# Result rows of a mixture of experts: weighted and added in DRAM by the scatters, one row read back per token

## The chip, the cores and the metric

One core of one Trainium2 chip runs the whole program. The metric is the device time of one execution in microseconds (us). TensorE (PE) multiplies matrices, VectorE (DVE), ScalarE (ACT) and GpSimd (POOL) do elementwise work, SyncE (SP) issues most DMAs, and POOL issues the indirect ones. Sixteen DMA engines carry the transfers of all queues.

## The reference

One layer of a decoder trunk for 520 tokens (512 of a prompt, 8 of running samples), model width 1024, all in float32. A first part (normalization, one input projection, three mixers, one output projection, residual) gives `x2`. The second part, to which the change belongs, is a mixture of 32 experts of which each token takes 4:

```python
h = rms_norm(x2, norm2_g) * (1 + sc2) + sh2
top_v, top_i = lax.top_k(h @ router_w + router_b, 4)
top_w = softmax(top_v)                       # weights of the 4 experts of a token
glu = g * sigmoid(1.702 * g)                 # g = min(x @ w_gate[e] + b_gate[e], 7)
yb  = ((u + 1) * glu) @ w_down[e] + b_down[e]  # u = clip(x @ w_up[e] + b_up[e], -7, 7)
y   = segment_sum(yb * row_w, row_tok)       # weighted sum over a token's 4 rows
out = rms_norm(x2 + g2 * y, final_g)
```

## The kernel before, in words

**Stages.** Up to some 260 us: conditioning vectors, input projection, mixers (a convolution among them, whose operand `stack` is built by sixteen DMAs, eight from SP and eight from POOL), output projection, router. From about 285 to 1262 us: the expert loop. Then the last stage, which combines the experts' rows, normalizes and writes the output.

**The expert loop.** Experts come in a fixed order of ranks (`ORDER`; rank 0 has the most tokens). Each has a width of 64 to 160 rows in blocks of 64 and 32 (`BLOCKS`); 45 blocks are scattered, and the last expert's one block isn't. SP streams the weights: 12 pieces of 1 MB for each expert (gate, up, down; `fetch`, line 524) into 18 buffers; a piece is issued when the one 18 before it has been used (`m_used`). TensorE does, for expert s: gate projection, up projection, turning (transposing) the gathered token rows for s+1, the down projection of s-1, and turning the activations of s. POOL gathers token rows (line 747) and scatters finished blocks (line 759), in one queue in program order; ScalarE copies a finished block out of PSUM into one of five staging buffers (`y_rows`, line 1062), and the semaphore `y_out` of a buffer tells that its scatter has landed. `find_rows` (20 small matmuls behind the first gate projection) turns one-hot tables that VectorE made into the gather and scatter indices.

**Where the rows go.** A scatter writes each row, 1024 values without its weight, to a DRAM place of its own: (token, which of its 4 choices). Tokens fill tiles of 128, so `y_scratch` has 128 x 20 rows. The scatter of the last expert is left out; a scatter of zeros at the loop's start fills its places.

**The last stage.** If there are more rows than the planned blocks hold, extra cycles run first (`extras`; none in these inputs): every engine loads their number and branches over the cycle. The last expert's block stays on chip: TensorE turns the router weights, ScalarE and TensorE make from them a one-hot matrix `pick` that already holds this expert's weights, and `last_y` holds the block and, below it, the bias rows of all experts' down projections. A matmul of the two adds the last expert and all biases to a tile. SP waits until all scatters have landed (line 591), then fetches 4 rows per token: 2 MB for each of four tiles of 128 tokens (line 607), with the residual tile `x2e` (512 KB, line 606) between them, and a small tile for the samples. TensorE adds 0, 2, 3 and 3 of the four rows of tiles 0 to 3 with diagonal weight matrices (line 2178); VectorE adds the others (lines 1649, 1652), multiplies by the gate `g2b` (1653), adds the residual (1654), and, when ScalarE has the sum of squares (1115), scales (1661). Tiles follow one another, `combine(t)` then `finish(t - 1)`. SP writes each tile out.

Of the kernel before, what the change touches and what calls it, by code (L numbers as in the profile page):

```python
# [14 lines left out]
P = 128  # L15
# [12 lines left out]
BY_PE = (0, 2, 3, 3)  # L28
# [78 lines left out]

EARLY, SECOND, HELD, MIDDLE = 3, 7, 11, 15
# [14 lines left out]
def trunk_program(nc, x_prompt, x_sample, state_pool, state_conv, state_lru_conv, state_lru_h, c_prompt, c_sample,  # L123
# [8 lines left out]
    def place(start, *items):  # L132
# [81 lines left out]
    (xsel, xsel2), _ = place(TABLES + 5888, ("xsel", [P, XTRA, E], BF16), ("xsel2", [P, XTRA, E], BF16))  # L214
# [8 lines left out]
    (xrow, raw2, sel, gidx01, gidx, sidx, sunit, qunit, gcur0, scur0, scur1), M2 = place(  # L223
        N0, ("xrow", [P, 2, D], F32), ("raw2", [P, NBUF - 12, CH], F32), ("sel", [P, 64], BF16),
        ("gidx01", [P, 2], I32), ("gidx", [P, COLS], I32), ("sidx", [P, COLS], I32), ("sunit", [P, COLS, 2], I32), ("qunit", [P, 15, 2], I32), ("gcur0", [P, 1], I32),
# [5 lines left out]
    (x2e, acc, pick, last_y, diag, diag_s, x2s, g2s, acc_s, out_s, same, hot_e, hot_col, keys), T0 = place(  # L231
        6 * CH * 4, ("x2e", [P, TT - 1, D], F32), ("acc", [P, 2, D], F32),
        ("pick", [P, 2, TT, P], F32), ("last_y", [P, 2, 512], F32), ("diag", [P, TT - 1, max(BY_PE), P], F32),
        ("diag_s", [NB, K, 32], F32), ("x2s", [P, 256], F32), ("g2s", [P, 256], F32), ("acc_s", [P, 256], F32),
# [3 lines left out]
    (yrow_s,), T2 = place(4 * CH * 4, ("yrow_s", [NB, K, D], F32))  # L238
    (yrow_a,), G1 = place(A0, ("yrow_a", [P, K, D], F32))
    (_, yrow_b), G2 = place(N0, ("xrow_pad", [P, 2, D], F32), ("yrow_b", [P, 3, K, D], F32))  # L240
    assert G2 <= M2
    yrow = (yrow_b[:, 0, :, :], yrow_b[:, 1, :, :], yrow_a[:, :, :], yrow_b[:, 2, :, :])
    (zero_y,), _ = place(B1, ("zero_y", [P, 512], F32))
    assert T0 <= 12 * CH * 4 and T1 <= 4 * CH * 4 and T2 <= 6 * CH * 4 and G1 <= A0 + 16384
# [5 lines left out]
    y_d = nc.dram_tensor("y_scratch", (P * CODES * 2, 512), F32).ap()  # L250

    ctx = ExitStack()
    with ctx:
# [63 lines left out]
        sde_done, diag_done, zero_rows, picked = sem("sde_done"), sem("diag_done"), sem("zero_rows"), sem("picked")  # L317
# [115 lines left out]
        def _(sp):  # L433
# [148 lines left out]
            sp.dma_start(last_y[64:64 + E, 0, :], moe_b_down[0, :, 0:512]).then_inc(bdn_loaded, 16)  # L582
            sp.dma_start(last_y[32:32 + E, 1, :], moe_b_down[0, :, 512:D]).then_inc(bdn_loaded, 16)
# [5 lines left out]
            sp.wait_ge(zero_rows, 16)  # L589
            for b in range(5):  # L590
                sp.wait_ge(y_out[b], n * 16 + 16 * y_uses(b) if b in X_BUFS else 16 * y_uses(b))
            rows_y = y_d.rearrange("(p t j h) d -> p t j (h d)", t=TT, j=K, h=2)
            sp.dma_start(yrow_s[:, :, :], rows_y[0:NB, TT - 1, :, :]).then_inc(fetched[TT - 1], 16)
            for t in range(TT - 1):
                if t == 1:
                    sp.wait_ge(picked, 1)
                    for g4 in range(4):
                        q = slice(32 * g4, 32 * g4 + NB)
                        for dst, src, c in ((x2s, x2_d[SEQ:TOK], 256 * g4), (g2s, mod_d[0:NB], 3 * D + 256 * g4)):
                            sp.dma_start(dst[q, :], src[:, c:c + 256]).then_inc(e_loaded, 16)  # L600
                if t == 2:
                    sp.wait_ge(at_ps, ALL_BLOCKS)
                if t == 3:
                    sp.wait_ge(m_used, n * 12 + (12 * E - 3))
                if t:
                    sp.dma_start(x2e[:, t, :], x2_d[t * P:t * P + P, :]).then_inc(fetched[t], 16)
                sp.dma_start(yrow[t], rows_y[:, t, :, :]).then_inc(fetched[t], 16)
            for g4 in range(4):
                sp.wait_ge(out_ready, 1)
                sp.dma_start(y_sample.rearrange("b s d -> (b s) d")[:, 256 * g4:256 * g4 + 256],  # L610
                             out_s[32 * g4:32 * g4 + NB, :]).then_inc(out_sent, 16)
            for t in range(TT - 1):
                sp.wait_ge(out_ready, t + 2)
                sp.dma_start(y_prompt[0].rearrange("(t p) d -> t p d", p=P)[t], out_t[:, t, :]).then_inc(out_sent, 16)
            sp.wait_ge(out_sent, 16 * (TT + 3))
# [3 lines left out]
        def _(g):  # L619
# [64 lines left out]

            g.wait_ge(z_ps, 1)
# [54 lines left out]
            link(g.memset(zero_y[:, :], 0.0))  # L740

            h2_last, y_last, yq_last = g.to_reg(TOK - 1), g.to_reg(P * CODES * 2 - 1), g.to_reg(P * CODES * 4 - 1)
# [14 lines left out]
            def rows_to(out, index, last, src, done):  # L757

                g.indirect_dma_start(  # L759
                    out=out, out_offset=bass.IndirectOffsetOnAxis(ap=index, axis=0), in_=src,  # L760
                    in_offset=None, bounds_check=last, oob_is_err=False).then_inc(done, 16)

            def scatter(s):

                unit = unit_of(ORDER[s])
                for b, w in enumerate(BLOCKS[WIDTH[s]]):
                    n = blocks_before(s) + b
                    g.wait_ge(y_a, n + 1)
                    if w == 64:
# [15 lines left out]
            at_last = unit_of(ORDER[E - 1])  # L785
            rows_to(y_d, sunit[:, at_last // 2, at_last % 2:at_last % 2 + 1], y_last, zero_y[:, :], zero_rows)
# [8 lines left out]
            def index(dst, src, at_, q):  # L795

                g.tensor_copy(dst[:, :], src).then_inc(cur_done, 1)
                g.wait_ge(cur_done, q * 3 + at_)
                g.sem_inc(cur_set, 1)

            def extra(q):
# [3 lines left out]
                rows_from(xrow[:, 0, :], gcur0[:, 0:1], P, x_rows[0])  # L805
                for b in range(2):
                    g.wait_ge(y_a, q * 2 + (SENT + b + 1))
                    index(scur[b], sunit[:, bass.ds(q + MAIN, 1), b], b + 2, q)
# [10 lines left out]
        def _(act):  # L819
# [196 lines left out]

            def sq2(t, n):
# [37 lines left out]
            def y_rows(s):  # L1055

                act.wait_ge(m_used, down_end(s + 1))
                for b, w in enumerate(BLOCKS[WIDTH[s]]):
                    n = blocks_before(s) + b
# [21 lines left out]
            def extra(q):  # L1081
# [3 lines left out]
                act.wait_ge(m_used, q * 12 + (12 * E + 8))  # L1085
                for b in range(2):
                    act.wait_ge(y_out[X_BUFS[b]], q * 16 + 16 * y_uses(X_BUFS[b]))
                    ac.activation(yst(X_BUFS[b]), bk[2 + b], ACT.Copy).then_inc(y_a, 1)
# [8 lines left out]
            for j in range(K):  # L1097
                ac.activation(diag_s[:, j, :], ident[0:NB, 0:32], ACT.Copy, scale=wts[0:NB, TT - 1, j:j + 1])\
                    .then_inc(diag_done, 1)
            for t in range(TT - 1):  # L1100
                for j in range(BY_PE[t]):
                    ac.activation(diag[:, t, j, :], ident[:, :], ACT.Copy, scale=wts[:, t, j:j + 1]).then_inc(diag_done, 1)

            act.wait_ge(m_used, n * 12 + 12 * E)
            ac.activation(last_y[0:64, 0, :], down_bank(E - 1, 0)[0:64, :], ACT.Copy).then_inc(y_a, 1)

            act.wait_ge(acc_done, 1)
            ac.activation(sq_e[:, 0:256], acc_s[:, :], ACT.Square, accum_out=cols[:, SSQ:SSQ + 1]).then_inc(sde_done, 1)
            act.wait_ge(yb_ps, 3)
            ac.activation(cols[:, RSTD:RSTD + 1], bk[6][:, 256:257], ACT.Sqrt, scale=1.0 / D,  # L1110
                          bias=cols[:, EPS:EPS + 1]).then_inc(sde_done, 1)
            for t in range(TT - 1):
                c1 = SSQ + 1 + t
                act.wait_ge(acc_done, t + 2)
                link(ac.activation(sq_e[:, :], acc[:, t % 2, :], ACT.Square, accum_out=cols[:, c1:c1 + 1]))
                ac.activation(cols[:, RSTD + 1 + t:RSTD + 2 + t], cols[:, c1:c1 + 1], ACT.Sqrt,
                              scale=1.0 / D, bias=cols[:, EPS:EPS + 1]).then_inc(sde_done, 1)
            act.wait_ge(tail_out, 128)
# [3 lines left out]
        def _(dve):  # L1122
# [411 lines left out]
            link(v.scalar_tensor_tensor(idx_f[:, :], found_p, float(CODES), idx_f[:, :], ALU.mult, ALU.add))  # L1534
# [18 lines left out]
            v.tensor_copy(task_i[:, E:E + XTRA], etab[0:1, E:E + XTRA]).then_inc(all_tables, 1)  # L1553

# [24 lines left out]
            for s in range(E):  # L1579
                clipped(up_end(s), [bank_of(U_BANKS, s, b) for b in range(len(BLOCKS[WIDTH[s]]))])  # L1580
# [19 lines left out]
            v.memset(pick[0:32, 1, :, :], 0.0)  # L1600
            v.memset(last_y[0:32, 1, :], 0.0)
# [17 lines left out]
            last.then_inc(picked, 1)  # L1619
            dve.wait_ge(m_used, n * 12 + 12 * E)  # L1620
            v.tensor_copy(last_y[64:P, 1, :], down_bank(E - 1, 0)[64:P, :]).then_inc(y_a, 1)
# [589 lines left out]
```

## Time and profile before

| | us |
|---|---|
| median of 3 runs | 1319.28 |
| lowest, highest | 1318.7, 1319.38 |
| the profiled execution's own time | 1318.33 |
| its span, first to last instruction | 1316.5 |
| TensorE busy | 1234.9 (94%) |
| VectorE busy | 286.8 (22%) |
| ScalarE busy | 193.4 (15%) |
| GpSimd busy | 140.7 (11%) |
| mean DMA rate | 370 GB/s, 486.97 MB |

The page gives busy times by engine, the span in 40 slices of 32.9 us, the DMA queues, the chain of work that ended last, and groups of instructions by line with what ended the idle time before them. Queue q1 carries what SP and ACT issue, q0 what POOL issues. Busy time of a pipelined engine is no sign of a limit by itself, and neither is a share averaged over stages; the rows below are read stage by stage.

### The profile page before, as it was taken

How to read it: one execution, taken by the hardware profiler on the slowest of the kernel's cores; microseconds unless marked ns; L12 is line 12 of the kernel's file. 1: busy time of each engine (PE TensorE's matmuls, PEld its weight loads, DVE VectorE, ACT ScalarE, POOL GpSimd, SP SyncE). 2: the span in 40 equal slices, each digit the busy share in tenths (PEclk: the TensorE clock that was granted, in tenths of full speed). 3: DMA queues.
4: the chain of work that ended last, by engine and by line, in shares of the span. 5: the costliest groups of instructions: out<-in, count | busy, mean ns of one | idle time of the engine just before them, and what ended most of it. 6: DMA issues, size and time to landing. Idle time of an engine off the chain costs nothing.

```text
span 1316.5 us, 19111 instructions
## 1 busy us (share of the span) xinstructions
PE 1234.9 (94%) x8148; PEld 550.7 (42%) x8148; DVE 286.8 (22%) x585; ACT 193.4 (15%) x335; POOL 140.7 (11%) x193
## 2 busy tenths in 40 slices
PE   5889979959999999999999999999999999999976
PEld 2768848833333333333333333333333333333322
DVE  2743872783010001010000000001010010000028
ACT  3515251210000100000000010000001001000021
POOL 2011035411100000000000100000000001000000
PEclk9999979969999999999999999999999999999998
DMA  9647379669999999999999999999999999999995
GB/s 363 193 132 258 96 272 293 235 262 420 420 420 422 420 421 422 408 409 418 409 409 420 421 415 419 422 419 404 418 422 420 421 420 421 422 421 422 422 339 225
DMA packets 92198, 486.97 MB, mean 370 GB/s; under 512 B 13737, under 2 KB 22036, under 8 KB 41398
## 3 DMA queue, kind: packets, MB, share of 16 engines
q1 hardware_dynamic: 82451, 462.04, 87.1%
q0 software_dynamic: 8800, 21.35, 4.4%
q10 hardware_dynamic: 859, 2.32, 0.4%
q8 instruction: 66, 1.08, 0.3%
q14 instruction: 22, 0.18, 0.0%
HBM read 470.78 MB, written 18.04 MB: 371 GB/s over the span
## 4 chain that ended last, share of the span: by engine, by line
PE 70%; DMA 16%; DVE 7%; SPq 3%; issue 1%; ACT 1%; ACTq 0%; DVEq 0%; POOLq 0%
PE psum L2029 54%; DMA raw<-in_moe_w_down 11%; PE psum L1684 4%; SPq L524 3%; DMA raw<-in_moe_w_gate 2%; PE psum L1679 2%; PE psum L1680 2%; PE psum L1681 2%; PE psum L2023 2%; PE psum L1851 1%; DMA cvs<-in_conv_dw 1%; DMA raw<-in_ada_w 1%; PE psum L1747 1%; SPq L489 1%; PE psum L1760 1%
## 5 line engine op out<-in xcount | busy, mean ns | idle before, releaser
L2029 PE MATMUL psum<-raw,aT 128*64 128x512 f32 (+1 forms) x1728 | 305.3, 537 | 9.6 <-DMA raw<-in_moe_w_down 9.4
L2029 PE MATMUL psum<-raw,xb 128*64 128x512 f32 (+1 forms) x1920 | 303.3, 512 | 0.2 <-DMA raw<-in_moe_w_gate 0.2
L2029 PE MATMUL psum<-raw,xa 128*64 128x512 f32 x1280 | 283.2, 593 | 3.6 <-DMA raw<-in_moe_w_up 3.6
L1564 DVE TENSOR_SCALAR act_t<-psum 128x512 f32<-128x512 f32 (+1 forms) x46 | 28.4, 642 | 874.5 <-PE psum L2029 874.5
L2029 PEld LDWEIGHTS psum<-raw,aT 128*64 128x64 f32 (+1 forms) x1728 | 99.8, 129 | 194.9 <-issue 166.8
L2029 PEld LDWEIGHTS psum<-raw,xb 128*64 128x64 f32 (+1 forms) x1920 | 100.6, 126 | 182.7 <-issue 166.7
L2029 PEld LDWEIGHTS psum<-raw,xa 128*64 128x64 f32 x1280 | 89.1, 137 | 177.4 <-issue 160.9
L747 POOL DMA_INDIRECT xrow<-h_scratch,gidx x24 | 26.6, 1109 | 445.1 <-PE psum L1684 417.6
L1047 ACT ACTIVATE glu<-psum 128x512 f32<-128x512 f32 (+1 forms) x46 | 24.2, 559 | 287.5 <-PE psum L2029 287.5
L1679 PE MATMUL psum<-hT_hi,w_hi 128*128 128x260 f32 x208 | 59.5, 286 | 0.0
L1680 PE MATMUL psum<-hT_lo,w_hi 128*128 128x260 f32 x208 | 59.0, 283 | 0.0
L1681 PE MATMUL psum<-hT_hi,w_lo 128*128 128x260 f32 x208 | 58.8, 283 | 0.0
L759 POOL DMA_INDIRECT y_scratch<-yst_a,sunit x22 | 21.9, 995 | 301.6 <-ACT yst_a L1062 266.6
L1062 ACT ACTIVATE yst_a<-psum 128x512 f32<-128x512 f32 (+1 forms) x27 | 14.5, 557 | 214.2 <-PE psum L2029 214.2
L1679 PEld LDWEIGHTS psum<-hT_hi,w_hi 128*128 128x128 f32 x208 | 39.2, 188 | 1.1 <-issue 1.1
L1681 PEld LDWEIGHTS psum<-hT_hi,w_lo 128*128 128x128 f32 x208 | 39.3, 189 | 0.0
L1680 PEld LDWEIGHTS psum<-hT_lo,w_hi 128*128 128x128 f32 x208 | 39.1, 188 | 0.1
L1684 PEld LDWEIGHTS psum<-ident,act_t 128*128 128x128 f32 x168 | 22.5, 208 | 27.6 <-issue 25.8
L1684 PEld LDWEIGHTS psum<-ident,xrow 128*128 128x128 f32 (+2 forms) x192 | 23.5, 198 | 22.9 <-issue 18.6
L759 POOL DMA_INDIRECT y_scratch<-yst_b,sunit x15 | 14.9, 992 | 169.3 <-ACT yst_b L1062 168.1
L2023 PE MATMUL psum<-btab,sel 128*64 128x512 bf16 (+1 forms) x216 | 31.8, 362 | 1.1 <-ACT xb L1072 1.1
L1684 PE MATMUL psum<-ident,xrow 128*128 128x128 f32 (+2 forms) x192 | 27.9, 290 | 4.2 <-DMA xrow<-h_scratch,gidx 4.2
(432 smaller groups left out, 936.1 us busy)
## 6 DMA issues: line engine op xcount, KB each, us to landing
raw<-in_moe_w_gate SPq DMA_DIRECT2D x128, 1024.0 KB, 27.1
raw<-in_moe_w_up SPq DMA_DIRECT2D x128, 1024.0 KB, 27.2
raw<-in_moe_w_down SPq DMA_DIRECT2D x128, 1024.0 KB, 27.4
raw<-in_ada_w SPq DMA_DIRECT2D x24, 1024.0 KB, 7.5
raw<-in_w_in SPq DMA_DIRECT2D x7, 1024.0 KB, 12.6
yrow_b<-y_scratch SPq DMA_DIRECT2D x3, 2048.0 KB, 14.6
x<-in_x_prompt SPq DMA_DIRECT2D x2, 2048.0 KB
raw<-in_w_out SPq DMA_DIRECT2D x4, 1024.0 KB, 12.5
```

The source lines that it names most:

```text
L524: sp.dma_start(buf(slot).rearrange("p (k n) -> p k n", k=2), src).then_inc(m_full[slot], 16)
L747: g.indirect_dma_start(out=out, out_offset=None, in_=h2_d, in_offset=bass.IndirectOffsetOnAxis(ap=index, axis=0), bounds_check=h2_last, oo ...
L759: g.indirect_dma_start(out=out, out_offset=bass.IndirectOffsetOnAxis(ap=index, axis=0), in_=src, in_offset=None, bounds_check=last, oob_is ...
L1047: ac.activation(glu[:, b, 0:bank.shape[1]], bank, ACT.Gelu_apprx_sigmoid).then_inc(glu_done, 1)
L1062: ac.activation(yst(n % Y_BUFS)[:, 0:8 * w], down_bank(s, b), ACT.Copy).then_inc(y_a, 1)
L1564: v.tensor_scalar(act_t[:, b, 0:bank.shape[1]], bank, 8.0, -6.0, ALU.min, ALU.max).then_inc(u_done, 1)
L1679: mm(out, lhi, rhi, start=start, stop=False)
L1680: mm(out, lhi, rlo, start=False, stop=False)
L1681: return mm(out, llo, rhi, start=False, stop=stop)
L1684: return nc.tensor.transpose(out, src, ident[0:rows, 0:rows])
L2023: mm(out[w * g4:w * g4 + w, :], sel[:, 0:w], btab[:, mat, 8 * w * g4:8 * w * g4 + 8 * w], start=True, stop=False)
L2029: last = mm(out[w * g4:w * g4 + w, :], x, weights[:, 8 * w * g4:8 * w * g4 + 8 * w], start=start, stop=stop)
```

## The change

`y_scratch` gets one row per token (520 rows, 2.1 MB) instead of one per token and choice. POOL zeroes it, with one DMA behind its loads of the convolution stack; the zero scatter at the loop's start is gone. Three more one-hot tables and 60 small matmuls (`find_weights`, behind the first up projection) place each row's weight beside its index, exact in three bfloat16 parts. ScalarE multiplies by it as it copies a block out of PSUM, and the scatters are accumulating DMAs (`compute_op` add). A token can be in several blocks, so each scatter waits for the one before it to land.

In the last stage SP loads the gate and norm rows and all four residual tiles while the loop's last blocks run, then eight small loads for the samples, and, when all scatters have landed, one row per token (512 KB for a tile). VectorE multiplies these rows by the gate; the last expert's block and the biases get the gate in `last_y`. TensorE adds the residual with an identity matrix and the last expert's rows into PSUM, and VectorE adds that sum. ScalarE's diagonal matrices are gone. The last tile is finished in two halves. TensorE's branch over the extra cycles is turned round, so that the last stage stands directly behind the branch, and the last expert's weights are made one piece later.

```diff
-    y_d = nc.dram_tensor("y_scratch", (P * CODES * 2, 512), F32).ap()
+    y_d = nc.dram_tensor("y_scratch", (TOK * 2, 512), F32).ap()
 # SP
             sp.wait_ge(m_used, n * 12 + 374)
...
-            sp.dma_start(x2e[:, 0, :], x2_d[0:P, :]).then_inc(e_loaded, 16)
             sp.dma_start(g2b[:, :], mod_d[NB:NC, 3 * D:4 * D].to_broadcast([P, D])).then_inc(e_loaded, 16)
             sp.dma_start(fgb[:, :], final_g.rearrange("(a n) -> a n", a=1).to_broadcast([P, D])).then_inc(e_loaded, 16)
+            for t in range(TT - 1):
+                sp.dma_start(x2e[:, t, :], x2_d[t * P:t * P + P, :]).then_inc(e_loaded, 16)
+            sp.wait_ge(picked, 1)
+            for g4 in range(4):
+                q = slice(32 * g4, 32 * g4 + NB)
+                for dst, src, c in ((x2s, x2_d[SEQ:TOK], 256 * g4), (g2s, mod_d[0:NB], 3 * D + 256 * g4)):
+                    sp.dma_start(dst[q, :], src[:, c:c + 256]).then_inc(e_loaded, 16)
             for b in range(5):
                 sp.wait_ge(y_out[b], n * 16 + 16 * y_uses(b) if b in X_BUFS else 16 * y_uses(b))
...
+                sp.dma_start(yacc[:, t, :], rows_y[t * P:t * P + P, :]).then_inc(fetched[t], 16)
+                if t == 0:
+                    for g4 in range(4):
+                        sp.dma_start(ys4[32 * g4:32 * g4 + NB, :], rows_y[SEQ:TOK, 256 * g4:256 * g4 + 256])\
+                            .then_inc(fetched[TT - 1], 16)
 # POOL
+            g.dma_start(y_d.rearrange("(p a) d -> p a d", a=10), zero_y[0:TOK // 5, :].unsqueeze(1).to_broadcast([TOK // 5, 10, 512]))\
+                .then_inc(zero_rows, 16)
...
-                    in_offset=None, bounds_check=last, oob_is_err=False).then_inc(done, 16)
+                    in_offset=None, bounds_check=last, oob_is_err=False, compute_op=ALU.add).then_inc(done, 16)
...
                     g.wait_ge(y_a, n + 1)
+                    if n:
+                        g.wait_ge(y_out[(n - 1) % Y_BUFS], 16 * ((n - 1) // Y_BUFS + 1))
 # ACT
-                    ac.activation(yst(n % Y_BUFS)[:, 0:8 * w], down_bank(s, b), ACT.Copy).then_inc(y_a, 1)
+                    weight = (wunit if w == 64 else wquart)[:, (unit + b) // 2, at_:at_ + 1]
+                    ac.activation(yst(n % Y_BUFS)[:, 0:8 * w], down_bank(s, b), ACT.Copy, scale=weight).then_inc(y_a, 1)
 # DVE
+            for c in range(3):
+                part = wparts[:, c, :, :].rearrange("p t j -> p (t j)").unsqueeze(2).to_broadcast([P, TT * K, COLS])
+                v.tensor_tensor(key_hot[:, :, c, :] if c < 2 else task_hot[:, :, :], task_hot[:, :, :], part, ALU.mult)\
+                    .then_inc(slots_done, 1)
...
+            dve.wait_ge(bdn_loaded, 32)
+            dve.wait_ge(e_loaded, 16 * (TT + 9))
+            v.tensor_tensor(last_y[64:96, 0, :], last_u[64:96, 0, :], g2b[64:96, 0:512], ALU.mult).then_inc(picked, 1)
...
+            def gated_rows(t):
+                dve.wait_ge(fetched[t], 16)
+                v.tensor_tensor(yacc[:, t, :], yacc[:, t, :], g2b[:, :], ALU.mult).then_inc(rows_done, 1)
+            def add_sum(t):
+                dve.wait_ge(rows_done, t + 1)
+                dve.wait_ge(yb_ps, SUM_AT[t])
+                v.tensor_tensor(two(yacc[:, t, :]), two(yacc[:, t, :]), psum[:, 2 * t:2 * t + 2, :], ALU.add)\
+                    .then_inc(acc_done, 1)
...
+            gated_rows(0)
+            gated_rows(1)
+            add_sum(0)
             combine_samples()
+            gated_rows(2)
+            add_sum(1)
+            finish(0)
+            gated_rows(3)
             finish_samples()
+            add_sum(2)
+            finish(1)
+            add_last(3, 0)
+            add_last(3, 1)
+            finish(2)
+            finish(3, 2)
 # PE
+            def find_weights():
+                pe.wait_ge(slots_done, 4)
+                for i in range(TT * K):
+                    for c in range(3):
+                        last = mm(bk[3][:, 2 * COLS:3 * COLS], slot_hot[:, i, :],
+                                  key_hot[:, i, c, :] if c < 2 else task_hot[:, i, :],
+                                  start=(i == 0 and c == 0), stop=(i == TT * K - 1 and c == 2))
+                last.then_inc(idx_ps, 1)
...
+            def residual(t):
+                for h in range(2):
+                    mm(bk[2 * t + h], ident[:, :], x2e[:, t, 512 * h:512 * h + 512], start=True, stop=False)
...
+            n = pe.value_load(task_i[0:1, N_AT:N_AT + 1], min_val=0, max_val=XTRA)
+            with pe.If(n < 1):
+                last_stage(0)
+            with pe.Else():
+                with pe.Fori(0, XTRA) as more:
+                    with pe.If(more < n):
+                        extra(more)
+                last_stage(n)
```

## Rows read from the trace of the kernel before

**Rows 1.** The page's 40 slices: GB/s moved by the DMA engines
```profile
...
GB/s 363 193 132 258 96 272 293 235 262 420 420 420 422 420 421 422 408 409 418 409 409 420 421 415 419 422 419 404 418 422 420 421 420 421 422 421 422 422 339 225
...
```

**Rows 2.** Stretches of the loop: length, busy us by engine, clock, DMA share, GB/s
```profile
...
300.00:330.00 30.00, 28.30 (x258) 11.31 (x256) 9.45 (x25) 2.23 (x5) 3.44 (x3) 1.00 1.01 419
...
700.00:800.00 100.00, 100.00 (x764) 37.59 (x764) 5.25 (x12) 8.83 (x20) 8.59 (x8) 1.00 1.01 419
...
1200.00:1250.00 50.00, 48.66 (x232) 17.31 (x230) 1.57 (x4) 4.45 (x8) 2.95 (x3) 1.00 1.01 421
...
```

**Rows 3.** Line 524 (weight loads), 330 to 360 us: issue to landing
```profile
...
DMA to landing us min/median/max: 9.0/10.2/11.8
```

**Rows 4.** Chain of waits from 1255 us: start us, us, what
```profile
...
1259.33 1.94 PE psum L2029 x8
...
1261.94 4.85 issue
...
1312.20 1.28 DVE out_t L1661
```

**Rows 5.** DMA queues (packets, MB, share) and issues (count, median us to landing)
```profile
...
q0 software_dynamic: 8800, 21.35, 4.4%
...
y_scratch<-yst_a,sunit POOLq DMA_INDIRECT x22, 6.9
...
y_scratch<-yst_b,sunit POOLq DMA_INDIRECT x15, 6.8
...
y_scratch<-yst_a,qunit POOLq DMA_INDIRECT x5, 6.9
...
y_scratch<-yst_b,qunit POOLq DMA_INDIRECT x3, 6.7
...
```

**Rows 6.** A stretch with the convolution stack's loads, columns as in rows 2
```profile
...
80.00:82.00 2.00, 2.00 (x19) 2.00 (x18) 1.37 (x4) 0.00 (x0) 0.00 (x0) 1.00 1.03 260
...
```

**Rows 7.** Chain of waits from 60 to 285 us, before the convolution
```profile
...
80.85 5.15 DMA stack<-a_conv
...
```

**Rows 8.** Timeline, first expert, 262 to 316 us: start us, us, engine, line
```profile
...
291.45 1.16 DVE L1512 TENSOR_TENSOR key_hot<-task_hot,codes 128x960 bf16<-128x960 bf16 x1
...
297.24 1.02 PE L2005 MATMUL psum<-key_hot,slot_hot 128*128 128x96 bf16 x20
...
307.45 0.17 DVE L1553 CAST task_i<-etab 1x24 int32<-1x24 f32 x1
...
309.80 1.13 PE L1684 MATMUL psum<-ident,xrow 96*128 96x96 f32 x8
...
```

**Rows 9.** Line 524, 1244 to 1246 us: duration ns, start; issue to landing
```profile
...
L524 SPq DMA_DIRECT2D raw<-in_moe_w_down x1: 1973/1973/1973, 1242.9 to 1242.9; - x1
...
DMA to landing us min/median/max: 26.9/26.9/26.9
```

**Rows 10.** Tile last_y, whole span: issue to landing of its two loads
```profile
...
DMA to landing us min/median/max: 16.2/19.8/23.5
```

**Rows 11.** Timeline 1240 to 1317 us, three instructions of the last stage
```profile
...
1247.11 1.19 SPq L583 DMA_DIRECT2D last_y<-in_moe_b_down  x1
...
1268.40 0.33 SPq L593 DMA_DIRECT2D yrow_s<-y_scratch  x1
...
1280.94 3.78 PE L2173 MATMUL psum<-last_y,pick 96*128 96x512 f32 x4
...
```

**Rows 12.** Groups of instructions, 1259 to 1317 us: count, busy us, mean ns
```profile
...
L1661 DVE SCALAR_TENSOR_TENSOR out_t<-acc,cols,fgb 128x1024 f32<-128x1024 f32 x4 | 5.1, 1285 | 0.1
L1654 DVE TENSOR_TENSOR acc<-acc,x2e 128x1024 f32<-128x1024 f32 x4 | 4.9, 1226 | 0.1
...
L1649 DVE SCALAR_TENSOR_TENSOR acc<-yrow_b,wts,psum 128x1024 f32<-128x1024 f32 x3 | 3.8, 1281 | 3.0 <-PE psum L2173 2.8
...
L1637 DVE SCALAR_TENSOR_TENSOR out_s<-acc_s,cols,fgb 32x256 f32<-32x256 f32 x4 | 1.9, 477 | 0.1
...
L1621 DVE COPY last_y<-psum 64x512 f32<-64x512 f32 x1 | 0.7, 695 | 2.4 <-PE psum L2029 2.4
...
```

More of the change, by code:

```diff
@@ L607, in _ @@
[L607 to L614, printed above, removed]
@@ L1105, in _ @@
[L1105 to L1112, printed above, removed]
+            act.wait_ge(m_used, n * 12 + 12 * E)
@@ L1113, in _ @@
+            ac.activation(last_u[0:64, 0, :], down_bank(E - 1, 0)[0:64, :], ACT.Copy).then_inc(y_a, 1)
+            act.wait_ge(picked, 5)
+            ac.activation(last_u[64:P, 1, :], down_bank(E - 1, 0)[64:P, :], ACT.Copy).then_inc(y_a, 1)
+            for t in range(TT - 2):
                 c1 = SSQ + 1 + t
[L1114 to L1115 removed]
+                act.wait_ge(acc_done, SDE_ACC[t])
+                if t == 1:
+                    act.wait_ge(sde_done, 2)
+                link(ac.activation(sq_e[:, :], yacc[:, t, :], ACT.Square, accum_out=cols[:, c1:c1 + 1]))
@@ new lines, in _ @@
+            at_end, c1 = yacc[:, TT - 2, :], SSQ + TT - 1
+            act.wait_ge(acc_done, TT)
+            link(ac.activation(sq_e[:, 0:512], at_end[:, 0:512], ACT.Square, accum_out=cols[:, c1:c1 + 1]))
+            link(ac.activation(cols[:, SSQ2:SSQ2 + 1], cols[:, c1:c1 + 1], ACT.Identity, scale=1.0 / D,
+                               bias=cols[:, EPS:EPS + 1]))
+            act.wait_ge(acc_done, TT + 1)
+            link(ac.activation(sq_e[:, 512:D], at_end[:, 512:D], ACT.Square, accum_out=cols[:, SSQ2 + 1:SSQ2 + 2]))
@@ L1118, in _ @@
+            ac.activation(cols[:, RSTD + TT - 1:RSTD + TT], cols[:, SSQ2 + 1:SSQ2 + 2], ACT.Sqrt,
+                          scale=1.0 / D, bias=cols[:, SSQ2:SSQ2 + 1]).then_inc(sde_done, 1)
             act.wait_ge(tail_out, 128)
@@ L2046, in project, with down @@
                     last.then_inc(m_used, 1)
-            def down(outs, widths, slot0, full, at_=0, between=None):
+            def down(outs, widths, slot0, full, at_=0, between=None, between_at=1):
                 for j in range(4):
                     slot = (slot0 + j) % NBUF
-                    if j == 1 and between:
+                    if j == between_at and between:
                         between()
@@ L2130, in extra @@
                 down((bk[2], bk[3]), (64, 64), X_SLOT + 8, full(8))
-            pe.wait_ge(all_tables, 1)
-            n = extras(pe, extra)
-            for t in range(TT):
-                out = bk[0][0:E, t * P:t * P + P] if t < 4 else bk[1][0:E, 0:P]
-                last = turn(out, wfull[:, t, :], P)
-            last.then_inc(WT_ps, 1)
             def last_weights():
@@ L2158, in _ @@
-            for g4 in range(4):
-                h, c = g4 // 2, 256 * (g4 % 2)
-                mm(bk[6][32 * g4:32 * g4 + 32, 0:256], pick[deep[h], h, TT - 1, 0:32], last_y[deep[h], h, c:c + 256],
-                   start=True, stop=False)
-            pe.wait_ge(fetched[TT - 1], 16)
-            for j in range(K):
-                for g4 in range(4):
-                    last = mm(bk[6][32 * g4:32 * g4 + 32, 0:256], diag_s[:, j, :], yrow_s[:, j, 256 * g4:256 * g4 + 256],
-                              start=False, stop=(j == K - 1))
@@ new lines, in residual, with last_rows, last_stage @@
+            def residual(t):
+                for h in range(2):
+                    mm(bk[2 * t + h], ident[:, :], x2e[:, t, 512 * h:512 * h + 512], start=True, stop=False)
+            def last_rows(t):
+                for h in range(2):
+                    last = mm(bk[2 * t + h], pick[deep[h], h, t, :], last_y[deep[h], h, :], start=False, stop=True)
+                    if t == TT - 2 and h == 0:
+                        last.then_inc(yb_ps, 1)
+                last.then_inc(yb_ps, 1)
+            def last_stage(n):
+                for t in range(TT):
+                    out = bk[0][0:E, t * P:t * P + P] if t < 4 else bk[1][0:E, 0:P]
+                    last = turn(out, wfull[:, t, :], P)
+                last.then_inc(WT_ps, 1)
+                pe.wait_ge(y_a, n * 2 + SENT)
+                pe.wait_ge(aT_a, n * 2 + ALL_BLOCKS)
+                c0 = first_chunk(E)
+                down([down_bank(E - 1, 0)], (64,), c0, full_at(c0), 2, last_weights, 2)
+                pe.wait_ge(e_loaded, 16 * (TT + 9))
+                residual(0)
+                pe.wait_ge(picked, 6)
+                residual(2)
+                last_rows(0)
+                pe.wait_ge(bdn_loaded, 32)
+                pe.wait_ge(y_a, n * 2 + (SENT + 2))
+                for g4 in range(4):
+                    h, c = g4 // 2, 256 * (g4 % 2)
+                    last = mm(bk[6][32 * g4:32 * g4 + 32, 0:256], pick[deep[h], h, TT - 1, 0:32], last_u[deep[h], h, c:c + 256],
+                              start=True, stop=True)
+                last.then_inc(yb_ps, 1)
+                residual(1)
+                last_rows(1)
+                pe.wait_ge(sde_done, 2)
+                mm(bk[6][:, 256:257], same[:, :], cols[:, SSQ:SSQ + 1], start=True, stop=True).then_inc(yb_ps, 1)
+                last_rows(2)
+                pe.wait_ge(sde_done, 3)
+                residual(3)
+                last_rows(3)
```

196 lines of the change are left out of this document (100 added, 96 removed).

## The prediction

> **What bounds the kernel now.** I read the page's 40 slices first. From the tenth slice on (296 us) the GB/s row stands at 404 to 422 in every slice but the last two [rows 1]; that stretch is the expert loop, which streams 384 weight pieces of 1 MB. The table by stretches says that both sides look full there: DMA share 1.01 and 419 to 421 GB/s, TensorE busy 94 to 100% [rows 2]. To see which of the two sets the pace I looked at how long a weight piece takes from issue to landing. The loop keeps 18 pieces; where TensorE is furthest behind (330 to 360 us) the shortest time is still 9.0 us [rows 3], nearly four pieces at 0.42 MB/us. So the DMA engines always have work queued, at the start of the loop too, and the stream from about 285 to 1262 us lasts as long as its bytes take. A MB more costs 2.4 us; a little more TensorE or VectorE work costs nothing while the queue holds.
>
> The stage after it comes from the chain of waits: TensorE starts the last weight piece of the last but one expert at 1259.33, then stands 4.85 us with nothing that releases it, and the last VectorE instruction ends at 1313.48 [rows 4]; the span ends at 1316.5, 3.0 us later. That is 57.2 us in which the scattered rows come back (8.5 MB) and VectorE combines them.
>
> **The change, part by part.** *Scatters that add.* There are 22 + 15 + 5 + 3 = 45 of them [rows 5]. What they write is 520 tokens x 4 rows of 4 KB = 8.5 MB, less the last expert's rows (at most 0.26 MB): 8.3 MB. Each byte now also needs the old value of its destination, so another 8.3 MB is read inside the stream. The trace has no accumulating DMA. Lower bound: 0, if an engine reads the old row while it is writing another one. It can't be a gain, since no byte of the loop goes except the 0.26 MB of zeros at its start (0.6 us). Middle: the engines pay for the second read as for any other, 8.3 / 0.42 = 20 us; at the rate of POOL's own queue (21.35 MB in 4.4% of 1316.5 us, 0.369 MB/us [rows 5]) it is 22. Upper bound: read and write one behind the other for each row, twice that, 40. I take 20, because a byte costs the same in the loop whichever queue it is on: with scatters and gathers among the weights the total keeps to about 420 at a share of 1.01.
>
> A rule bears on this price, which no run here shows yet. The Trainium skill, in Collectives: The Full Stack, section "The bandwidth ceiling: the fold count and why AG ≠ RS ≠ AR", says that a DMA that adds needs two source reads where a copy needs one, that both go through the same read side, and that reducing transfers therefore ran at about half the rate of copying ones. By it the sum below keeps its 20 us, and the gain in the last stage is not enough.
>
> *The order of the scatters.* Each now waits for the one before it to land: a median of 6.7 to 6.9 us from issue to landing [rows 5]. Behind that wait in POOL's queue stand the gathers of activation rows. Forty-five scatters in 950 us leave 21 us for each, and a block of three waits for two landings while TensorE has at least a projection to do before it releases the next gather. Cost 0; beyond about 20 us of landing the five staging buffers would fill and the loop would stall.
>
> *Zeroing 2.1 MB early.* POOL issues it behind its eight loads of the convolution stack, near 78.5 us. There the engines are full (share 1.03 [rows 6]), and SyncE's half of that stack lands at 86.0 us as part of the chain [rows 7], with TensorE's convolution behind it. 2.1 MB at the 260 GB/s of that stretch is 8 us of engine time, and two queues share the engines. Less than half of SyncE's MB is left then: 2.5 us late (0 to 5). TensorE's later stages follow that start, so I let it pass through. The new wait of ScalarE for these zeros is met 130 us later: 0.
>
> *Weight tables.* VectorE adds five short instructions and three of 960 elements (1.16 us each) after its last table at 307.6: it ends near 312.3. TensorE, which turned to the next rows at 309.80, waits until then and does 60 small matmuls (20 took 1.02 us): 5.6 us late, with the row turns and all that follows queued behind [rows 8]. The queue depth of 9 us covers it, barely: 0.5 us (0 to 3). Twelve short copies at the second expert, and ScalarE's scale in an instruction that it did anyway: 0.
>
> *The last stage*, on the clock of the old profile. The last weight piece is issued at 1242.9 and lands 26.9 later, 1269.8 [rows 9]. The bias rows of the down projection come behind it; the later of their two loads is issued at 1247.11, and they take up to 23.5: 1270.6 [rows 10, 11]. Now both row broadcasts and all four tiles of the residual follow in SyncE's queue before anything else, 3.1 MB at 0.42, 7.5 us, and eight small loads: 1279. VectorE's first multiplies wait for all of them, and behind that wait stands its whole last stage. In the old kernel three of these tiles came later, between the result rows. From 1279 on: four multiplies for the last expert (two of about 0.6, two of 0.7) to 1281.6; then four gate multiplies of 1.22, three sums from PSUM of 1.28 and two halves of 0.7, three finishes of 1.28 with a short reciprocal (0.2), one in halves (1.5), and the samples (three operations of a quarter of the 1.22 and a little overhead, 0.4 each, and the 1.9 of their final scaling) [rows 12]: 19 us. Add 1 us for gaps and 1.3 for the first sum, which waits for four TensorE matmuls (3.78 for such a group [rows 11]) beside two multiplies. VectorE ends at about 1303.2, the span 3.0 later: 1306. Saved: 10 us.
> The result rows are not late for this. The old fetch started at 1268.40 [rows 11], and 2.1 MB more land by 1284, the last needed at about 1290. The 4.85 us that TensorE stood are covered: its last product can't start before 1269.8. Bounds: if the loads are no limit, TensorE's products (1271.7) and the picks behind them let VectorE start at about 1274: 15 saved. If the last scatter takes 20 us to land, the rows come at 1287 and 5 are saved.
>
> The sum on the old execution's span: 1316.5 + 20 + 2.5 + 0.5 - 10 = 1329.5. Around its span that execution had 1318.33 - 1316.5 = 1.8 us, and it was 0.95 us below the median of the runs, 1319.28. So 1332 as a median.
>
> **Rivals.** *The old rows are read for nothing.* If the read side of the engines has room while they write, the 20 us go and the sum is 1316.5 + 0 + 2.5 + 0.5 - 10, a median of 1312: faster. For it: nothing in the trace shows the two directions of an engine apart. Against: 420 GB/s is not exceeded in any slice of the loop, also in those with scatters. It decides at a price of 7 us; below that the change gains.
> *The old rows are read for part of the price*, 7 to 10 us: 1319 to 1322, at its lower end no change.
> *The add is dearer than a copy*, each row's write waiting for its read, or landings of 20 us that stall the staging buffers: 40 us instead of 20, 1352. For it: scatters are 2 KB pieces, and the wait chain makes every landing count. Against: 45 scatters have 950 us.
>
> **How the numbers follow.** The forecast has a chance of 0.58; with the bounds of its terms combined it spans 1325 to 1340. The free read has 0.22, the part price 0.08, the dearer add 0.12. The range from 1311 to 1347 cuts off about half of the free read and most of the dearer add. A difference of 0.2%, 2.6 us, is about what a measurement of this kernel can tell from none. Faster by more than that: the free read and a little of the part price, 0.24. Within it: 0.09. Slower: 0.67.
>
> **What would show it.** Right: the same 402 MB of weights take about 20 us more between the first expert and the last, at a share of 1.01 but with fewer GB/s (near 410), landings of weights still 27 us, and POOL's queue at a share of 6% instead of 4.4%. VectorE's first multiply of the last stage starts some 9 us after the last weight has landed, and from there to the end it is 27 us. The convolution starts 2 to 3 us later than 86.09. Wrong: the loop keeps its length, or TensorE waits in it for something other than weights; or scatter landings above 20 us with idle DMA slices.

## The result and the profile after

The changed kernel takes 1340.73 us (median of 4 runs, 1335.72 to 1342.03) beside 1319.32 before: 1.0156 times as long, with a 95% interval of 1.0139 to 1.0173. So it is slower by 1.6%, as forecast, and the forecast of 1332 is 9 us short. The profiled execution took 1341.06, with a span of 1339.3 where the old one had 1316.5: 22.8 us more. I put those on the forecast's terms by three marks on TensorE.

| | before | after | longer by |
|---|---|---|---|
| to the first expert's row turn | 281.5 | 293.3 | 11.8 |
| from there to the last down piece of the last but one expert | 977.8 | 999.3 | 21.5 |
| from there to the end | 57.2 | 46.7 | -10.5 |

*The front.* The chain of waits of the changed kernel, before the convolution (start us, us, what); [rows 7] has the line of before:
```profile
...
81.08 3.90 SPq L489
...
85.02 12.39 DMA stack<-a_conv
97.50 15.83 PE psum L1926 x128
...
```
The convolution starts at 97.50 instead of 86.09. SyncE issues the last load of its stack at 85.02 instead of 80.85, and that load takes 12.39 us where it took 5.15. What lies beside that load is in the issues of the changed kernel from 60 to 110 us (count, KB each, median us to landing), and in its stretches (length, busy us by engine, clock, DMA share, GB/s):
```profile
...
y_scratch<-zero_y POOLq DMA_DIRECT2D x1, 2080.0 KB, 18.8
stack<-a_conv SPq DMA_DIRECT2D x8, 135.0 KB, 6.8
...
```
```profile
...
80.00:84.00 4.00, 3.44 (x29) 3.23 (x27) 2.51 (x6) 0.53 (x1) 0.00 (x0) 1.00 0.99 263
84.00:88.00 4.00, 0.00 (x0) 0.00 (x0) 3.64 (x8) 0.08 (x1) 0.00 (x0) 0.96 0.88 218
88.00:92.00 4.00, 0.00 (x0) 0.00 (x0) 2.58 (x9) 0.00 (x0) 0.00 (x0) 0.50 0.86 239
92.00:96.00 4.00, 0.00 (x0) 0.00 (x0) 0.00 (x0) 0.00 (x0) 0.00 (x0) 0.50 0.85 229
...
```
The write of zeros runs from 78.5 to 97.3. TensorE stands from 84 us (0.00 busy in three rows), its granted clock is at the lower of its two levels from 88 us (0.50), and the DMA engines move 218 to 239 GB/s. Two rows from 80 to 88 us, in which both queues have work, show how the engines were shared (queue, packets, MB, share of the engines' time):
```profile
...
q0 software_dynamic: 547, 1.51, 73.2%
q1 hardware_dynamic: 241, 0.41, 20.7%
...
```
GpSimd's queue (q0), with the zeros and the last of its own stack loads in it, takes 73.2% of the engines' time, and SyncE's stack loads (q1) get 20.7%.

*The loop.* The slices of the page, the software queue and the stretches of the changed kernel, beside [rows 1], [rows 5] and [rows 2]:
```profile
...
GB/s 362 185 193 160 157 238 281 240 230 421 399 405 415 410 417 413 400 405 414 398 402 411 413 407 421 404 408 412 414 397 416 416 414 407 412 417 414 416 335 136
...
q0 software_dynamic: 12512, 23.38, 6.9%
...
```
```profile
...
300.00:330.00 30.00, 27.20 (x300) 12.35 (x298) 25.98 (x69) 2.23 (x5) 2.02 (x2) 1.00 1.01 422
700.00:800.00 100.00, 100.00 (x834) 38.62 (x832) 7.81 (x18) 8.75 (x19) 11.97 (x8) 1.00 1.02 410
...
1200.00:1250.00 50.00, 49.94 (x242) 17.39 (x238) 3.23 (x6) 4.20 (x8) 3.10 (x2) 1.00 1.02 412
...
```
Two columns have to be read at once: the share is as full as before (1.02 for 1.01), and the GB/s fell from 419 to 410 where scatters run (and not at 300 to 330 us, ahead of the first, which is issued at 364). The engines are as busy as before and move fewer bytes.

*The last stage.* The chain of waits of the changed kernel from 1280 us, and two lines of VectorE's timeline (start us, us, engine, line), for [rows 4] and [rows 11]:
```profile
...
1292.63 1.96 PE psum L2114 x8
...
1301.20 10.48 DMA g2s<-mod_scratch
...
1311.72 6.05 PE psum L2232 x8
...
```
```profile
...
1311.77 0.68 DVE L1676 TENSOR_TENSOR last_y<-last_u,g2b 32x512 f32<-32x512 f32 x1 [7.69 <-DMA g2s<-mod_scratch]
...
1335.26 1.42 DVE L1728 SCALAR_TENSOR_TENSOR out_t<-yacc,cols,fgb 128x512 f32<-128x512 f32 x2
```
VectorE and TensorE both stand until the last of the small loads has landed, at 1311.7, 8.1 us after the last weights (1303.6). From there to the end it is 27.5 us.

### The profile page after: what moved, and what is told of

It is laid out like the page before. It is cut to its first block, busy times and chain, and to the rows that moved or that the text cites. A ratio compares the mean times of both kernels' runs of the same rounds, so it can differ in the third digit from the quotient of the medians.

```text
span 1339.3 us, 19199 instructions
## 1 busy us (share of the span) xinstructions
PE 1229.6 (92%) x8160; PEld 547.2 (41%) x8160; DVE 285.6 (21%) x605; ACT 195.0 (15%) x327; POOL 167.1 (12%) x193
## 3 DMA queue, kind: packets, MB, share of 16 engines
q0 software_dynamic: 12512, 23.38, 6.9%
HBM read 464.39 MB, written 19.90 MB: 362 GB/s over the span
## 4 chain that ended last, share of the span: by engine, by line
PE 62%; DMA 24%; DVE 7%; SPq 4%; ACT 2%; issue 1%; ACTq 0%; DVEq 0%; POOLq 0%
PE psum L2114 46%; DMA raw<-in_moe_w_down 18%; PE psum L1759 3%; SPq L524 3%; DMA raw<-in_moe_w_gate 2%; PE psum L1754 2%; PE psum L1755 2%; PE psum L1756 2%; PE psum L2108 1%; PE psum L1926 1%; DMA cvs<-in_conv_dw 1%; DMA stack<-a_conv 1%; DMA raw<-in_ada_w 1%; SPq L489 1%; DMA g2s<-mod_scratch 1%
## 5 line engine op out<-in xcount | busy, mean ns | idle before, releaser
L765 POOL DMA_INDIRECT y_scratch<-yst_a,sunit x22 | 34.5, 1570 | 313.1 <-ACT yst_a L1081 290.6
L1062 ACT ACTIVATE glu<-psum 128x512 f32<-128x512 f32 (+1 forms) x46 | 24.2, 559 | 288.3 <-PE psum L2114 288.3
L765 POOL DMA_INDIRECT y_scratch<-yst_b,sunit x15 | 23.5, 1566 | 189.7 <-ACT yst_b L1081 151.1
L1081 ACT ACTIVATE yst_a<-psum,wunit 128x512 f32<-128x512 f32 x22 | 15.0, 686 | 218.9 <-PE psum L2114 218.9
L1759 PE MATMUL psum<-ident,xrow 128*128 128x128 f32 (+2 forms) x192 | 27.9, 290 | 3.8 <-DMA xrow<-h_scratch,gidx 3.8
## 6 DMA issues: line engine op xcount, KB each, us to landing
raw<-in_moe_w_gate SPq DMA_DIRECT2D x128, 1024.0 KB, 27.9
raw<-in_moe_w_down SPq DMA_DIRECT2D x128, 1024.0 KB, 28.9
raw<-in_w_out SPq DMA_DIRECT2D x4, 1024.0 KB, 12.4
```

Source lines behind the costliest of these rows:

```text
L765: g.indirect_dma_start(out=out, out_offset=bass.IndirectOffsetOnAxis(ap=index, axis=0), in_=src, in_offset=None, bounds_check=last, oob_is ...
L1062: ac.activation(glu[:, b, 0:bank.shape[1]], bank, ACT.Gelu_apprx_sigmoid).then_inc(glu_done, 1)
L1759: return nc.tensor.transpose(out, src, ident[0:rows, 0:rows])
```

## The experiments

The theory after this: the adding scatters cost 21 us of DMA time, the early write of zeros 11, the last stage gives 10.5 back, and the three add up. The rivals: the loop is longer by the order of the scatters or the new weight tables; the front by something else than the write; the last stage is set by the last weights and not by the loads behind them.

**Scatters that overwrite (plain).**
```
-  in_offset=None, bounds_check=last, oob_is_err=False, compute_op=ALU.add)
+  in_offset=None, bounds_check=last, oob_is_err=False)
```


> The changed kernel with scatters that overwrite a row in place of adding to it; the sums over a token's rows are left out, all else stays, the order of the scatters too. If the loop's 21.5 us are the second read of the accumulating scatters, the loop from the first expert's row turn to the last expert's down pieces goes back to the length of the kernel before (about 966 us where the changed kernel has 988) and the time is 1318 to 1321. If they come from the order of the scatters or from the weights that the evictions apply, the time stays at 1338 to 1342.

Measured: 1317.62 us (10 runs), 0.9987 of before (0.9976 to 0.9998). Its software queue, its row of bytes read and written in HBM (the chip's DRAM) and a stretch of its loop, and after them the HBM row of the changed kernel:
```profile
...
q0 software_dynamic: 9376, 23.37, 5.0%
...
HBM read 464.39 MB, written 19.90 MB: 367 GB/s over the span
...
700.00:800.00 100.00, 100.00 (x810) 37.79 (x810) 6.72 (x16) 9.80 (x21) 10.01 (x9) 1.00 1.02 419
...
```
```profile
...
HBM read 464.39 MB, written 19.90 MB: 362 GB/s over the span
```
The loop is back at 419 GB/s. Between the marks of the table above it takes 981.7 us, where the changed kernel took 999.3 and the kernel before 977.8. So most of its loss is the add, and not the order of the scatters or the weights, which are still in this kernel; plain_mid and the part on the weight tables, below, come back to the 3.9 us that are left. The page counts the same megabytes for both kernels: the add shows in the queue's share (6.9 for 5.0%) and its packets (12512 for 9376), not in its bytes.

**The order of the scatters alone (before_order).**
```
  g.wait_ge(y_a, n + 1)
+ if n:
+     g.wait_ge(y_out[(n - 1) % Y_BUFS], 16 * ((n - 1) // Y_BUFS + 1))
```


> The kernel before, with one wait more: each scatter is issued when the one before it has landed, as in the changed kernel. If the order is free (a block is evicted every 25 to 30 us and a scatter lands in 7), the time stays at 1317 to 1322. If the order is part of the loop's loss, it is over 1325.

Measured: 1319.31 us (10 runs), 0.9997 (0.9988 to 1.0006). The order is free with plain scatters, which land in 6.0 to 6.8 us (medians) here.

**The zero write alone (before_zero).**
```
+ z_d = nc.dram_tensor("z_scratch", (TOK * 2, 512), F32).ap()
  ...
+ g.dma_start(z_d..., zero_y[0:TOK // 5, ...]).then_inc(zero_rows, 16)   # behind GpSimd's stack loads
```


> The kernel before with one thing added: the early 2 MB zero write, into a scratch of its own. If that write alone is the front's loss, the convolution starts at 97 to 98 us and the time is 1330 to 1332. If it needs something else of the change, the convolution starts at 86 to 89 us and the time is 1319 to 1322.

Measured: 1326.29 us (4 runs), 1.0061 (1.0044 to 1.0078). Its chain of waits:
```profile
...
81.63 11.66 DMA stack<-a_conv
93.38 15.56 PE psum L1857 x128
...
```
The same load is late in the same way with nothing else of the change there: the convolution starts at 93.4 and the first row turn at 288.8 (281.5 before). So the write is the cause, but it took 7 us here (8 by the ratio) and not the 11 that I expected. In three traces of the changed kernel and its variants with the early write the convolution starts at 95.3 to 97.5; in the kernels without it at 86.1 to 88.2. The last load takes about as long in all four kernels with the write (11.7 to 12.4 us); what differs is its issue, at 81.6 here and at 83.0 to 85.0 there. Why SyncE gets to it sooner in the old kernel stays open.

**The zero write 100 us later (zero_late).**
```
- g.dma_start(y_d..., zero_y[0:TOK // 5, ...]).then_inc(zero_rows, 16)   # behind the stack loads
  for n in range(8):
      ...                                                  # a mod_scratch group
+     if n == 3:
+         g.dma_start(y_d..., zero_y[0:TOK // 5, ...]).then_inc(zero_rows, 16)
```


> The changed kernel with the 2 MB zero write moved behind the fourth mod_scratch group of GpSimd, some 100 us later. If the front's 11.8 us are that write's bytes beside the last stack loads, the convolution starts at 86 to 87 us again and the time is 1328 to 1331. If the later start has another cause (GpSimd's fill of the zero tile, TensorE's new instructions), or the write takes the same time from other loads at its new place, the time stays at 1338 to 1342.

Measured: 1337.72 us (4 runs), 1.0141 (1.0123 to 1.016). The convolution starts at 88.2, as the theory says, and the time hardly moves. The chains of waits of this kernel and of the kernel before, near 180 us, say why:
```profile
...
182.42 20.19 DMA raw<-in_ada_w
...
```
```profile
...
179.62 13.10 DMA raw<-in_ada_w
...
```
GpSimd issues the write at 181.0, beside the next load that TensorE waits for, and that one takes 7 us more; the first row turn is at 290.7. So the second case of the expectation came true, and the test was badly placed: I had moved the write to another stretch with a full DMA share (1.06 from 180 to 190 us in the kernel before) without looking at the stretch.

**Both suspects out (plain_late).** The edits of plain and zero_late together.


> The changed kernel with both suspected costs out: scatters that overwrite (the sums over a token's rows are left out) and the late zero write. If the three terms simply add up, what is left is the last stage's gain alone, 10.5 us, and the time is 1307 to 1311. If they overlap (a cost that hides behind the other), it is over 1313.

Measured: 1318.65 us (10 runs), 0.9995 (0.9982 to 1.0008). No better than plain, as far as the interval goes, for the same reason: the convolution starts at 87.0, but the load beside the write takes 19.80 us and the first row turn is at 288.3. That the time is over 1313 is therefore no sign of costs that overlap, as the expectation had put it.

**The zero write in a stretch with room (zero_mid).** As zero_late with `n == 1`; in the kernel before, the DMA share there is 0.40 and 0.25 (130 to 140 and 140 to 150 us).


> The changed kernel with the 2 MB zero write moved behind the second mod_scratch group (about 130 us), ahead of the stretch from 140 to 160 us in which zero_late's DMA engines stand nearly idle (share 0.03 to 0.33). If the write costs only by the loads that it runs beside, it is hidden here: the convolution starts at 86 to 88 us, the first row turn at 282 to 285 us and the time is 1331 to 1334. If the write costs wherever it stands, the first row turn stays at 290 us and the time at 1337 to 1341.

Measured: 1329.61 us (4 runs), 1.0085 (1.007 to 1.01). Its chain of waits and its stretches (columns as above):
```profile
...
81.49 5.69 DMA stack<-a_conv
87.27 15.31 PE psum L1927 x128
...
```
```profile
...
130.00:140.00 10.00, 10.00 (x79) 9.77 (x78) 8.39 (x16) 1.25 (x2) 0.00 (x0) 1.00 0.92 270
140.00:150.00 10.00, 10.00 (x79) 9.77 (x78) 7.77 (x20) 2.67 (x5) 0.00 (x0) 1.00 0.46 138
...
```
The write still takes 16.4 us to land, but TensorE is busy throughout (10.00 of 10.00), and the first row turn is at 282.4: the front's loss is gone. The write costs by the loads that it runs beside.

**The last stage's gain by itself (plain_mid).** The edits of plain and zero_mid together.


> As zero_mid, with scatters that overwrite (the sums over a token's rows are left out). If the write is hidden at its new place, this is the last stage's gain less the weight tables' 3 us, alone: 1310 to 1313. If not, it stays where plain and plain_late are, 1316 to 1320.

Measured: 1308.47 us (4 runs), 0.994 (0.992 to 0.9961): faster than before, by 8 us by the ratio and 9 by the medians. That is about the 10.5 us of the last stage, so the three terms do add up. Beside zero_mid it differs in the add alone, and 1329.61 - 1308.47 = 21.1 us is the add's price (19 by the two ratios). The two kernels start the first row turn at 281.4 and 282.4 and reach the turning of the router weights (`wfull`), behind the loop, at 1260.8 and 1283.8: 22.0 more for the add. From 335 to 1250 us TensorE waits for nothing but weights in either of them, 24.7 us in zero_mid and 9.3 in plain_mid, and ScalarE, which fills the staging buffers, waits for TensorE alone: the add's longer landings hold up neither. Before_branch, below, has 979.8 for the same stretch, plain_mid 979.4, so the weight tables, for which the expectation had taken off 3 us, cost nothing in that execution.

**TensorE's branch turned (before_branch), and the same kernel once more (before_tuned).** In the kernel before, the last stage now stands inside the branch that is taken:
```
- n = extras(pe, extra)
- ...
+ with pe.If(n < 1):
+     last_stage(0)
+ with pe.Else():
+     ...
+     last_stage(n)
```


> The kernel before with TensorE's branch turned, so that the last stage stands inside the branch that is taken, as in the changed kernel. The 4.85 us in which TensorE stands at the end of the loop go. If the last weights, which land later than that, set the end, the time is 1318 to 1320; if the stand is on the path, it is 1314 to 1316.

> The same kernel as before_branch, one look more for its trace: the same 1318 to 1320 or 1314 to 1316.

Measured: 1319.12 us (11 runs), 1.0002 (0.9993 to 1.0011); before_tuned 1319.04 in its one run. TensorE's last down product starts at 1272.6 (1272.1 in before_tuned) instead of 1277.0 and the end does not move. The chain of waits shows what is late next:
```profile
...
1263.59 6.67 DMA y_scratch<-yst_b,sunit
...
1275.45 19.58 DMA yrow_a<-y_scratch
1295.03 0.04 issue
1295.08 5.42 PE psum L2177 x12
...
```
The last scatter lands at 1270.3, and the row reads issued behind it, 2 MB a tile, hold TensorE until 1295. It is these reads that are late next, and not the last weights, which the expectation had named.

**A quarter of the residual loads (short_x2e).**
```
- for t in range(TT - 1):
-     sp.dma_start(x2e[:, t, :], x2_d[t * P:t * P + P, :]).then_inc(e_loaded, 16)
+ sp.dma_start(x2e[:, 0, :], x2_d[0:P, :]).then_inc(e_loaded, 16)
```


> The changed kernel with one of the four residual tiles loaded and used for all four (three quarters of the residual are left out), so 1.5 MB less in the last stage. If these loads and the small ones queued behind them set when the last stage begins to multiply, its 46.7 us shrink by 3 to 5 us and the time is 1335 to 1338. If the last weights or TensorE set it, the time stays at 1339 to 1342.

Measured: 1335.5 us (4 runs), 1.0119 (1.0097 to 1.0141). The chain of waits:
```profile
...
1293.35 1.96 PE psum L2113 x8
...
1301.96 6.40 DMA g2s<-mod_scratch
1308.40 2.94 PE psum L2231 x4
...
```
The small loads land 3.3 us sooner, with the loop ending 0.7 later, and the last stage takes 42.2 us instead of 46.7 (from 1293.35 to the end of the span, which is 1335.5 us long, by chance the same figure as the median). The bytes in SyncE's queue set its start; TensorE's last down product begins at 1305.4 here and at 1305.0 in the changed kernel, so the last weights are not what changed.

**Two tries at a faster kernel before (before_loads, before_small).** Both start from before_branch, with BY_PE = (0, 2, 3, 2): TensorE adds two rows of the last tile instead of three, and VectorE one more. They issue the eight small loads ahead of the wait for the scatters, and before_loads the three later residual tiles too:
```
+ for t in range(1, TT - 1):                       # before_loads alone
+     sp.dma_start(x2e[:, t, :], x2_d[t * P:t * P + P, :]).then_inc(fetched[t], 16)
+ sp.wait_ge(picked, 1)
+ ...                                              # the eight small loads
  for b in range(5):
      sp.wait_ge(y_out[b], ...)
```


> The kernel before with TensorE's branch turned, the three later residual tiles and the eight small sample loads issued ahead of the wait for the scatters (the DMA share is 0.69 to 0.85 there), and TensorE taking two rows of the last tile in place of three. If the bytes of the row reads set the end of the last stage, 3 to 5 us go: 1314 to 1317. If TensorE's and VectorE's work behind the last read sets it, the time stays at 1318 to 1320.

> As before_loads, but the three later residual tiles go back behind the wait for the scatters, so that the first row reads don't queue behind them; the eight small sample loads stay ahead of it. In before_loads VectorE was busy without a break from 1286.5 us to the end. If the start of that work sets the end, it begins some 4 to 8 us earlier (1278 to 1282 us) and the time is 1312 to 1316. If the rows' bytes set it, the time is 1317 to 1320.

Measured: before_loads 1320.48 us (11 runs), 1.0015 (1.0006 to 1.0024); before_small 1319.2 (12 runs), 0.9995 (0.9986 to 1.0005). In VectorE's timeline of before_loads, the first line of its combining and the last:
```profile
...
1286.51 1.28 DVE L1649 SCALAR_TENSOR_TENSOR acc<-yrow_b,wts,psum 128x1024 f32<-128x1024 f32 x1 [2.80 <-PE psum L2172]
...
1315.19 1.28 DVE L1661 SCALAR_TENSOR_TENSOR out_t<-acc,cols,fgb 128x1024 f32<-128x1024 f32 x1
```
The rows are in earlier (the DMA share is 0.62 from 1290 to 1295 us, where before_branch still has 1.01), but the sample rows land behind the residual tiles, and VectorE then works 30 us almost without a break. In before_small it starts at 1281.06, waits for rows and TensorE in between, and ends 0.5 us sooner than in before_branch by the span. Two limits of about the same length seem to lie on each other there, the reads and VectorE's work: taking from one alone gained nothing. No version that computes the whole result beat the kernel before.

## Why the prediction was right in its direction and short in its size

- *What bounds the loop*: right. The share is full before and after, TensorE waits there for weights alone (from 335 us on), and the add came through whole.
- *Scatters that add*, 20 us: 21.1 by zero_mid beside plain_mid (19 by the ratios, 22.0 by the traces). The Trainium skill, in Collectives: The Full Stack, section "The bandwidth ceiling: the fold count and why AG ≠ RS ≠ AR", states for the reductions of collectives that the add needs two source reads. These 19 to 22 us, beside 20 for as many bytes again, agree with that in size. What the engines do in that time these runs don't show: the profile's page counts no second read. The free read (1312), the part price (1319 to 1322) and the dearer add (1352) fall with this number.
- *The order of the scatters*, 0: right (before_order for plain scatters; for adding ones, whose landings take 8.3 to 9.1 us in place of 6.7 to 6.9, by the waits of zero_mid).
- *Zeroing*, 2.5 us (0 to 5): this is the step that failed. It measured 11.8 in the profiled execution, 7.0 alone in the old kernel, and by the changed kernel beside zero_mid 9 (ratios 1.0156 and 1.0085) or 11.1 (medians). My working set 8 us of engine time against the rest of SyncE's stack and took 2.5 of it, because the two queues share the engines and less than half of that stack was left. The trace has SyncE's eight issues stretched from 8.42 to 14.14 us, and the stack is complete only about when the write has landed (97.3, with the convolution at 97.50; in the other kernels with the early write the convolution starts 2.4 to 4.8 us ahead of that landing). From 80 to 88 us GpSimd's queue moved 1.51 MB and SyncE's 0.41, nearly four fifths to one fifth: the share that SyncE's loads kept is what the working had too high. GpSimd's queue had more packets as well, 547 beside 241, so turns of one packet each, with both queues always ready, don't explain the shares. What sets them stays open; no run changed the packets or the order. That the delay then passes through whole was right.
- *Weight tables*, 0.5 us: the chain is as worked out, TensorE waits 2.05 us for VectorE's last product and then does the 60 matmuls, in 1.5 us where 3.1 were worked out: the row turn comes 3.6 us late instead of 5.6. In plain_mid nothing of it is left by the loop's end (979.4 and 979.8 above). It is not so in every execution. In the traces of plain and short_x2e TensorE's granted clock falls to the lower level behind this wait (a mean of 0.55 and 0.53 from 325 to 330 us; it stays at 1.00 behind the same wait in the changed kernel and plain_mid), the DMA engines move 349 and 344 GB/s from 330 to 335 us where the kernel before moves 424, and the loops are 981.7 and 1002.9 us long beside 976.9 in plain_mid and 999.3 in the changed kernel. So the tables cost from nothing to some 4 us; that the clock makes the difference is read from these two traces, and no run tests it. TensorE's timeline of the changed kernel, for [rows 8]:
```profile
...
309.14 1.02 PE L2080 MATMUL psum<-key_hot,slot_hot 128*128 128x96 bf16 x20
...
323.82 0.22 PE L2089 MATMUL psum<-key_hot,slot_hot 128*128 128x48 bf16 x2 [2.05 <-DVE task_hot L1590]
...
325.35 1.11 PE L1759 MATMUL psum<-ident,xrow 96*128 96x96 f32 x8
...
```
- *The last stage*, -10 us: -10.5, by the working given. The loads in SyncE's queue set its start (short_x2e), 19.1 us after the second mark of the table where 19.7 were worked out. Then 27.5 us follow (27 were forecast). Part of that agreement is luck: VectorE stands 3.3 us for TensorE's sums, where 1.3 had been allowed, and the rest came out 1.5 us shorter. The 4.85 us for which TensorE stood before were covered (before_branch).
- *The signs*: the loop has the fewer GB/s at a full share. The weights land in 27.9 to 28.9 us (27 was named) and GpSimd's queue has 6.9% (6 was named); the convolution is 11.4 us late and not 2 to 3. One reading was a little off: the loop's slices reach 422 GB/s, not 420, which changes no term.

With 11.8 in place of 2.5 the forecast's sum, 1329.5, is 1338.8 beside the measured span of 1339.3. Zero_mid, where the write is hidden, takes 1329.6, 2 us below the forecast of 1332.

## What to carry to other kernels

In a stretch where the DMA engines are full, price an accumulating transfer as about twice its bytes, as these scatters cost, and compare that with the bytes it saves elsewhere: here some 21 us in the loop bought 10 at the end. A bulk write that nobody waits for is not free: put it where the stretches show the DMA share low and the critical engine busy, and look at that stretch before moving it. A stall that a chain of waits shows can't be priced until what is late behind it has been named and timed: the 4.85 us of before_branch were worth nothing.

## What the runs showed of the hardware

- The add does not show in the page's bytes (464.39 MB read with it and without it), only in packets, in queue share and in GB/s at a full share: 410 for 419. The scatters' instructions on GpSimd grew as well, from 1.0 us (999 ns in plain) to 1.57.
- A write of 2.1 MB took 16.4 to 20.4 us to land in eight kernels and at three places, also where the share was only 0.46 to 0.92 (zero_mid).
- With two queues to serve, the engines gave 73.2% of their time to GpSimd's, with the write of zeros in it, and 20.7% to SyncE's loads (changed kernel, 80 to 88 us).
